# Query and key columns of the second attention block taken over high and low part at once, and hand-overs between stages put in another order

**Trace summary.** The page is one execution under the profiler, slowest core; times in us unless marked ns, Lnnn a source line. Parts: engine busy times, 40 slices in busy tenths (PEclk is TensorE's granted clock), DMA queues, the critical chain, the costliest instruction groups (busy, mean ns, idle before and its releaser), DMA issues.

```text
span 1234.7 us, 17865 instructions
## 1 busy us (share of the span) xinstructions
PE 1211.1 (98%) x6976; PEld 1053.5 (85%) x6976; DVE 942.8 (76%) x1269; ACT 673.0 (55%) x1064; POOL 138.6 (11%) x256
## 2 busy tenths in 40 slices
PE   7999999999999999999999999999999999999997
PEld 7889888888879888888888888888887888888886
DVE  6757699888866588998888798776666778677665
ACT  6656644444576777444446745344576455343445
POOL 4000330000120012000002200000207510000002
PEclk8999999999999999999999999999999999999999
DMA  8844376565445445665554575555455126655540
GB/s 249 243 139 138 119 247 201 192 204 190 152 153 171 137 140 174 213 206 180 177 198 163 170 239 185 192 180 185 145 171 170 59 80 229 205 190 186 196 145 35
DMA packets 149015, 214.52 MB, mean 174 GB/s; under 512 B 4410, under 2 KB 114428, under 8 KB 148932
## 3 DMA queue, kind: packets, MB, share of 16 engines
q1 hardware_dynamic: 145612, 205.39, 50.9%
q0 software_dynamic: 1632, 4.71, 1.4%
q10 hardware_dynamic: 1688, 3.28, 0.8%
HBM read 212.30 MB, written 1.06 MB: 173 GB/s over the span
## 4 chain that ended last, share of the span: by engine, by line
PE 90%; ACT 4%; DVE 3%; issue 1%; POOL 1%; DMA 0%; POOLq 0%; ACTq 0%; DVEq 0%
PE work L2304 24%; PE work L2307 12%; PE acc L1903 10%; PE acc L1904 10%; PE acc L1905 9%; PE work L1903 5%; PE work L1904 5%; PE work L1905 5%; PE work L2110 2%; ACT w_hi L693 2%; PE work L1925 2%; PE acc L2086 1%; PE work L2290 1%; PE work L2292 1%; PE work L2278 1%
## 5 line engine op out<-in xcount | busy, mean ns | idle before, releaser
L1236 DVE TENSOR_TENSOR w_lo<-raw,w_hi 128x2048 fp32r<-128x2048 f32 (+1 forms) x194 | 439.9, 2276 | 40.1 <-ACT w_hi L693 40.1
L693 ACT ACTIVATE w_hi<-raw 128x2048 fp32r<-128x2048 f32 x195 | 369.2, 1898 | 66.4 <-PE work L2307 60.2
L2304 PE MATMUL work<-hT_both,w_hi 128*128 128x512 f32 x1280 | 318.8, 391 | 0.0
L2304 PEld LDWEIGHTS work<-hT_both,w_hi 128*128 128x128 f32 x1280 | 234.8, 188 | 45.2
L2307 PEld LDWEIGHTS work<-hT_both,w_lo 128*128 128x128 f32 x1280 | 174.6, 190 | 12.5
L2307 PE MATMUL work<-hT_both,w_lo 128*128 128x256 f32 x1280 | 178.5, 282 | 0.0
L1903 PE MATMUL acc<-w_hi,aux_hi 128*128 128x512 f32 x400 | 157.9, 395 | 0.0
L1904 PE MATMUL acc<-w_lo,aux_hi 128*128 128x512 f32 x400 | 156.7, 392 | 0.0
L1905 PE MATMUL acc<-w_hi,aux_lo 128*128 128x512 f32 x400 | 155.8, 390 | 0.0
L1024 ACT ACTIVATE aux_hi<-Z 128x256 fp32r<-128x256 f32 x88 | 36.9, 419 | 193.7 <-DVE Z L1633 105.6
L1604 DVE TENSOR_REDUCE Z<-work 128x256 f32<-128x512 f32 x88 | 60.5, 688 | 90.9 <-PE work L2307 89.3
(11 more groups left out here) (256 smaller groups left out, 1811.1 us busy)
## 6 DMA issues: line engine op xcount, KB each, us to landing
raw<-in_ffn_w_in SPq DMA_DIRECT2D x44, 1024.0 KB, 5.1
raw<-in_ffn_w_out SPq DMA_DIRECT2D x22, 1024.0 KB, 5.1
raw<-in_w_gate SPq DMA_DIRECT2D x22, 1024.0 KB, 5.4
raw<-in_w_up SPq DMA_DIRECT2D x22, 1024.0 KB, 5.3
raw<-in_w_down SPq DMA_DIRECT2D x22, 1024.0 KB, 5.0
raw<-in_na_w_qkv SPq DMA_DIRECT2D x12, 1024.0 KB, 7.4
raw<-in_da_w_qkv SPq DMA_DIRECT2D x12, 1024.0 KB, 5.3
raw<-in_ple_w_gate SPq DMA_DIRECT2D x8, 1024.0 KB, 5.1
```

The source lines that it names most:

```text
L693: act.activation(w_hi[:, n % RING, 0:size], raw[:, n % RAW, 0:size], ACT.Copy).then_inc(hi_done, 1)
L1236: dve.tensor_tensor(w_lo[:, n % RING, 0:size], raw[:, n % RAW, 0:size], w_hi[:, n % RING, 0:size].bitcast(F32), ALU.subtract).then_inc(lo_ ...
L2304: pe.matmul(b.rearrange("p (e s) -> p e s", e=2), v[0][:, k, cols(c % 2)], hT_both[:, k, :, :], start=k == 0, stop=False)
```

**Starting point.**

| what | before |
|---|---|
| device time, median of 3 | 1236.28 us |
| the profiled execution's own time | 1236.42 us |
| its span in the profile | 1234.7 us |
| granted TensorE clock, mean | 0.997 |
| PE (matmul) busy | 1211.1 us, 98% |
| DVE (VectorE) busy | 942.8 us, 76% |
| ACT (ScalarE) busy | 673.0 us, 55% |
| POOL (GpSimd) busy | 138.6 us, 11% |
| share of PE in the chain that ended last | 90% |

**Computes.**

```python
def diff_attention(h, w_qkv, lam, subln_g, w_o, t5_table, lambda_init):
    q, k, v = jnp.split(h @ w_qkv, 3, axis=-1)      # (256 x 1024) @ (1024 x 3072)
    q = q.reshape(B, S, DA_HEADS, 2, DA_HEAD_DIM).transpose(0, 2, 3, 1, 4) * (DA_HEAD_DIM ** -0.5)
    k = k.reshape(B, S, DA_HEADS, 2, DA_HEAD_DIM).transpose(0, 2, 3, 1, 4)
    ...
        s = jnp.einsum('bhmqd,bhmkd->bhmqk', qb, k).astype(jnp.float32) + bias[None, :, None]
        a = jax.nn.softmax(s, axis=-1)
        w = a[:, :, 0] - lam_full * a[:, :, 1]
        return jnp.einsum('bhqk,bhkd->bhqd', w.astype(v.dtype), v)
    ...
    return o @ w_o

# first block:  for i in (0, 1): attention (neighbourhood, then differential), conv-GLU FFN,
#               gate = sigmoid(rms_norm(x) @ ple_w_gate); x = x + gate * (p @ ple_w_proj)
# second block: swiglu FFN, mixer (hgrn2 + latent attention), swiglu FFN, the same gate, final norm
```

**Patch.** In phase 3 each half column of queries or keys (128 outputs, 256 tokens) is now eight matmuls of high weight against both parts of the activations side by side (512 columns), then eight of low weight against the high part (256 columns). The two halves of the bank are added on VectorE by a reduction, where before ScalarE copied 256 columns. The rest of the diff moves calls: `feed`, `tile_parts`, `pre`, `gates`, `normed`, `added` and `turn_scales` at the ends of phases 2, 4, 5, 6 and 8 and inside phases 3 and 7, takes two waits out of GpSimd's program in phase 7, and gives phase 7 a scale row of its own (`rb7`).

```diff
-        rb = z(12504, 12760)
+        rb, rb7 = z(12504, 12760), gb[:, HGW + S:HGW + 2 * S]
...
                     for g in range(2):
                         evacuated(pool, G["cum"] + g)
-                    evacuated(pool, G["hq0"])
-                    evacuated(pool, G["hq1"])
                     fall(0)
...
             # ScalarE, end of phase 2
+                if ph == 2:
+                    gates(2, 1)
+                    pre(3, 0)
+                    feed(b + 6)
+                    gates(2, 2)
+                    gates(2, 3)
+                    tile_parts(3, 0, range(4))
+                    gates(2, 4)
+                    pre(3, 1, (0,))
+                    tile_parts(3, 0, range(4, 6))
+                    pre(3, 1, (1,))
+                    tile_parts(3, 0, range(6, 8))
+                    pre(3, 1, (2,))
+                    feed(b + 7)
+                    tile_parts(3, 1)
+                    return
...
             # ScalarE, attention3: all sixteen calls go
-                columns_out(3, 0)
-                columns_out(3, 1)
...
             # ScalarE, last steps of an FFN before a gate phase
-                        if i == 3:
-                            tile_parts(ph + 1, 0)
+                        if i >= 2:
+                            tile_parts(ph + 1, 0, range(4 * i - 8, 4 * i - 4))
                         g = pp_bank(ph + 1, i)
                         evac(g, pp[:, i // 2, (i % 2) * 512:(i % 2) * 512 + 512], bank(g))
-                        feed(nb + 4 if i else 0)
...
             # VectorE
+            def column3(n):
+                g, f = G[f"c3.{n}"], n // 4 * 2 + n % 2
+                full(dve, g)
+                if n // 2 % 2 == 0:
+                    v = bank(g).rearrange("p (e t c) -> p t c e", e=2, t=T)
+                    step, size = v.ap[2]
+                    src = bass.AP(v.tensor, v.offset + step * (size - 1), [v.ap[0], v.ap[1], [-step, size], v.ap[3]])
+                    dst = qT[:, f, :].rearrange("p (t c) -> p t c", t=T)
+                else:
+                    src, dst = bank(g).rearrange("p (e s) -> p s e", e=2), kT[:, f, :]
+                dve.tensor_reduce(dst, src, AX.X, ALU.add).then_inc(bank_free[g % WORK], 1)
+
             def attention3():
                 b = B[3]
                 feed(b + 6)
+                for n in range(4):
+                    column3(n)
                 scores(3, 0)
                 scores(3, 1)
+                column3(4)
                 weights(3, 0)
+                column3(5)
+                column3(6)
+                weights(3, 1)
                 feed(b + 7)
-                weights(3, 1)
+                column3(7)
...
             # TensorE
             def half_columns(ph, n):
-                v, g = slab(B[ph] + COLUMN_SLABS[ph][n // 2]), G[f"c{ph}.{n}"]
+                g, s = G[f"c{ph}.{n}"], B[ph] + COLUMN_SLABS[ph][n // 2]
                 b = open_bank(pe, g)
+                if ph == 3:
+                    hi, lo = [w[:, s % RING, :].rearrange("p (k n) -> p k n", k=KT) for w in (w_hi, w_lo)]
+                    pe.wait_ge(hi_done, s + 1)
+                    for k in range(KT):
+                        pe.matmul(b.rearrange("p (e s) -> p e s", e=2), hi[:, k, cols(n % 2)], hT_both[:, k, :, :],
+                                  start=k == 0, stop=False)
+                    pe.wait_ge(lo_done, s + 1)
+                    for k in range(KT):
+                        ins = pe.matmul(b[:, 0:S], lo[:, k, cols(n % 2)], hT_hi[:, k, :], start=False, stop=k == KT - 1)
+                    ins.then_inc(bank_full[g % WORK], 1)
+                    return
+                v = slab(s)
...
-                            if c == 0 and n == 12 and ph != 6:
+                            if c == 0 and n == 12:
                                 turn_scales(ph)
...
-                        if i == 3:
+                        if i == 2:
                             turn_x(ph + 1, 0)
```

More of the change, by code:

```diff
@@ L766, in scales_out @@
                 act.wait_ge(scales_full, UNSCALED.index(ph) + 1)
-                act.activation(rb, acc[:, 0, 0:S], ACT.Copy).then_inc(scales_ready, 1)
+                act.activation(rb7 if ph == 7 else rb, acc[:, 0, 0:S], ACT.Copy).then_inc(scales_ready, 1)
             def gated_end(ph):
@@ L798, in gated_end_unscaled @@
                 gates(ph, 4)
-                pre(ph + 1, 1, (0, 1))
+                pre(ph + 1, 1)
+                tile_parts(ph + 1, 1)
                 feed(b + 7)
-                tile_parts(ph + 1, 1)
-                pre(ph + 1, 1, (2,))
                 table(ACT.Silu)
@@ L931, in attention3 @@
                 values_out(3, 0, 1)
-                columns_out(3, 0)
-                columns_out(3, 1)
                 feed(b + 6)
-                columns_out(3, 2)
-                columns_out(3, 3)
                 feed(b + 7)
                 unit_exps(3, 0)
-                columns_out(3, 4)
                 unit_exps(3, 1)
-                columns_out(3, 5)
-                columns_out(3, 6)
                 weights_turned(3, 0)
                 feed(b + 8)
-                columns_out(3, 7)
                 head_squares(3, 0)
@@ L957, in attention3 @@
                 head_squares(3, 2)
-                columns_out(3, 8)
                 head_squares(3, 3)
                 feed(b + 11)
-                columns_out(3, 9)
                 feed(b + 12)
-                columns_out(3, 10)
                 output_parts(3, 0)
-                columns_out(3, 11)
                 feed(b + 14)
-                columns_out(3, 12)
                 unit_exps(3, 4)
                 unit_exps(3, 5)
-                columns_out(3, 13)
-                columns_out(3, 14)
                 weights_turned(3, 4)
                 feed(b + 15)
-                columns_out(3, 15)
                 head_squares(3, 4)
@@ L980, in attention3 @@
                 weights_turned(3, 6)
-                feed(b + 16)
                 weights_turned(3, 7)
@@ L1008, in ffn @@
                     if c % 2 == 0:
-                        feed(b + 3 * j + (3 if c or kind == "glu" else 4))
+                        feed(b + 3 * j + (3 if c else 4))
                     elif c < FT - 1:
@@ L1017, in ffn @@
                     if c % 2 == 0:
-                        feed(b + 3 * j + (4 if c or kind == "glu" else 5))
+                        feed(b + 3 * j + (4 if c else 5))
                     elif c == FT - 1:
@@ L1154, in mixer @@
                 decay(4)
-                feed(b + 16)
                 decay(5)
                 decay(6)
+                feed(b + 16)
                 act.wait_ge(dec_in, len(LEVELS))
@@ L1369, in gated_end @@
                 b = B[ph] + 1
+                if ph == 2:
+                    add_gated(2, 0)
+                    add_gated(2, 1)
+                    feed(b + 5)
+                    normed(3, 0)
+                    feed_half(0)
+                    tile_parts(3, 0, range(4))
+                    add_gated(2, 2)
+                    add_gated(2, 3)
+                    tile_parts(3, 0, range(4, 6))
+                    add_gated(2, 4)
+                    feed_half(1)
+                    tile_parts(3, 0, range(6, 8))
+                    normed(3, 1)
+                    tile_parts(3, 1)
+                    return
                 add_gated(ph, 0)
@@ L1534, in attention3 @@
                 feed(b + 10)
+                column3(8)
                 scaled_outputs(3, 0)
+                column3(9)
+                column3(10)
+                output_parts(3, 0)
                 feed(b + 11)
-                output_parts(3, 0)
+                column3(11)
                 scores(3, 4)
-                feed(b + 12)
+                column3(12)
                 scores(3, 5)
                 weights(3, 4)
+                column3(13)
+                feed(b + 12)
+                column3(14)
+                column3(15)
+                weights(3, 5)
                 feed(b + 13)
-                weights(3, 5)
                 feed(b + 14)
@@ L1548, in attention3 @@
                 weights(3, 7)
-                feed(b + 16)
+                feed(b + 15)
                 scaled_outputs(3, 1)
+                feed_half(0)
                 output_parts(3, 1)
+                feed_half(1)
                 feed(b + 18)
@@ L1621, in ffn @@
                     if c == 0:
-                        feed(b + (4 if kind == "ffn" else 3))
+                        feed(b + 4)
                     if c >= 2:
@@ L1650, in ffn, with added @@
                     feed(nb + 2)
-                def added(t):
-                    for q in range(2):
+                def added(t, qs=range(2)):
+                    for q in qs:
                         dve.wait_ge(down_done, d0 + FT - 1 + 2 * t + q)
@@ L1661, in ffn @@
                     post_scaled(ph, 1)
-                    tile_parts(ph + 1, 0, range(4))
+                    tile_parts(ph + 1, 0, range(2))
                     post_added(ph, 1)
```

(20 more changed lines are left out.)

**Estimate beforehand.** TensorE was taken to bound the kernel, in phase 3 and at nearly all hand-overs. The sum was 1236.3 - 1.5 + 0.5 - 2.0 = 1233.3 us, with a range of 1229.0 to 1238.0 us.

**Effect.** New time over old: 1.0075, so slower.

| what | before | after |
|---|---|---|
| device time, median | 1236.28 us | 1245.04 us (1244.92 to 1246.75, 4 runs) |
| ratio to before, 95% interval | | 1.0075 [1.0063, 1.0087] |
| the profiled execution's span | 1234.7 us | 1243.3 us |
| granted TensorE clock, mean | 0.997 | 0.992 |
| PE busy | 1211.1 us | 1213.5 us |

The account below looks back on a forecast made before the run.

Parts of the forecast that it names:

- TensorE bounds the kernel, and the streamed columns stay 768 a step, so the wide form saves 1.5 us: Phase 3 half columns on TensorE: a wide pair takes 0.346 us against 0.36 us for three matmuls; 1.5 us saved.
- 16 reductions of 0.69 us add 11 us to VectorE and take 6 us off ScalarE: Phase 3: VectorE gains 16 reductions, 11.0 us in all; ScalarE loses 16 copies of 0.379 us, 6.1 us.
- 0.5 us of new waits: Phase 3: VectorE has room on average and banks are needed again three matmul groups later; 0.5 us charged.
- The strongest way to a slower time: Phase 3: reductions queue ahead of score and weight steps, costing TensorE 0.69 us per head, nothing won at hand-overs; 1240.3 us.
- The hand-overs give 2 us: Between phases: the new order touches about six hand-overs, 0.3 us each, 2 us won in all.

**Why the prediction was wrong.**

**The main cause.** The slowdown comes from where VectorE's slab conversions (`feed`) stand in its program for the second attention block, and not from the wide matmuls or from the reductions. With all sixteen reductions kept and only the late feeds (with one `weights` call and ScalarE's one feed) put back to the places that they had before, the kernel took 1229.9 us against 1245.0 us. With VectorE's late feeds kept and no reduction at all, it took 1243.8 us, against 1231.2 us with the same old matmuls and the feeds in their old places. The first pair shows that the reductions alone do not cause the loss, the second that the order suffices for 12.6 us of it; the rest, up to 2.5 us, needs both.

**How a late feed costs so much.** A raw slab lies in one of three buffers, which is refilled only when VectorE has subtracted it. A feed put 5 us later (429.1 in place of 424.4 us) delayed a DMA (431.4 in place of 426.7 us); ScalarE, which had that slab ahead of the exponentials, idled 5.8 us; VectorE waited for the exponentials; and the next feed, behind that wait in VectorE's program, left TensorE without its low part for 4.5 us. With ScalarE's exponentials moved ahead of the slab and nothing else the time fell from 1245.0 to 1240.8 us, so this link is shown. The Trainium skill, page "PSUM — Partial Sum Buffer", section "Engine vs sequencer instructions", says that the queues of ScalarE and VectorE are strict FIFO; the traces agree, in that each subtraction ran only after the waiting instruction ahead of it.

**Step by step.**
- *TensorE bounds the kernel, and the streamed columns stay 768 a step, so the wide form saves 1.5 us*: right in mechanism and about right in size. The sixteen half columns took TensorE 47.2 us before and 46.0 us with the feeds in their places, 1.2 us less.
- *16 reductions of 0.69 us add 11 us to VectorE and take 6 us off ScalarE*: right (0.686 us each, 10.8 us in all), and of little weight for the time.
- *0.5 us of new waits*: this is the step that failed. It was argued from VectorE's mean load (11.9 of 15 us) and from the distance at which a bank is needed again. Both are true and neither is the question. VectorE's program for the phase had been reordered, and what each moved feed released was not followed: the next DMA, and through it ScalarE and VectorE again. The second attention block, from its first scores on, took 14.7 us more of span where 0.5 us was charged; of it 4.5, 2.8 and 2.9 us are single new waits of TensorE; most of the rest fits the dips of the clock, by the estimate below. Even with the feeds in their places 1.0 us of new wait stayed, ahead of one head's scores, so that the wide form nets about 0.2 us and not the 1.0 us of the forecast (335.4 against 335.6 us from the start of the first FFN to that of the second).
- *The strongest way to a slower time*: the forecast had the reductions queue ahead of scores and weights, 0.69 us for each of eight heads, 1240.3 us. It named the right engine and the wrong item, and the time came out beyond it. What stood in the way were a slab conversion of 2.28 us placed behind a wait, and, with the first two feeds put forward, two conversions in one piece (4.48 us) ahead of the scores.
- *The hand-overs give 2 us*: right in sign, sized too small. With the second attention block wholly as before, the rest of the change took 1231.2 against 1235.9 us, 4.7 us less. In the changed kernel's trace most of it lies between the start of the first gated FFN and that of the second (4.9 us less), which takes in the mixer's two ends; the forecast had counted 0.3 us for each of six from one window's idle time. Which of the moved calls wins it was not tried.

**How the parts add.** From the changed kernel's 1245.0 us: the first two late feeds put forward give back 7.1 us, the next two with one `weights` call 3.1 us, those at the end of the phase 4.9 us, together 15.1 us. That leaves 1229.9 us, 5.9 us under the kernel before on the same chip (1235.8 us): 4.7 us of it come from the hand-overs. Of the 1.3 us between 1231.2 us, with this phase as before, and 1229.9 us the wide form explains only about 0.2 us; 0.8 us lie in the traces ahead of 142 us, where the kernels do not differ.

**The clock.** After the 4.5 us wait the granted clock of TensorE fell: the window 445 to 455 us had 0.85 of full speed on average, that of 455 to 465 us 0.83, a mean of the levels of 2.4 and 1.2 GHz, and eight of the 256-column products took 1.89 us there and not 1.11. The records have three dips to half the clock in this phase, of 3.4 us each, at 444.6, 458.3 and 489.0 us, within 1 us of the ends of the three new waits, and none in this phase in the run with all feeds in place. The Trainium skill, page "TensorE: Matmul & The Clock Gate", section "HAM oscillation — how this bites in real kernels", describes a matmul loop that waits for a DMA in each turn and then starts the next batch at the lower clock. The trace agrees: behind the first wait it is 1.89 in place of 1.11 us. What the dips alone cost was not measured by itself. An estimate from the timeline: in the dip behind the second wait the 512-column products start 0.43 us apart, after it 0.23 us, so 3.4 us of dip cost about 1.6 us, and three of them some 4.8 us beside the 10.2 us of waits.

**What to carry to other kernels.**

Where a buffer ring feeds several engines, look in a diff first for a producer's call that moved behind a wait: follow what its release starts (the DMA, the engine that waits for it, and back) before adding up durations. An engine's mean load says nothing about that; the sign in a trace is a stretch in which all engines and the DMA are less busy at once. Added work on a half-idle engine can cost little (11 us of reductions left one wait of 1.0 us here) if the calls that others wait for stay ahead of it.

**What the runs showed of the hardware that was not expected.**

- Waits of TensorE of 1.9 to 5.6 us, in a kernel that otherwise keeps it busy 98% of the time, mostly came with a dip to half the clock. The traces of the changed kernel, of the two with some feeds put forward, of the one with the exponentials moved and of the one with the late feeds alone have eleven of them in the second attention block: nine came with a dip of 3.4 or 6.8 us that began at most 1.6 us before or after the end of the wait, and two, of 1.9 and 3.0 us, with none. Such a wait costs more than its length, but by how much can't be told from the length: one of 2.8 us had a dip of 3.4 us in one kernel and of 6.8 us in another.
- Where the last feeds were moved back in part, the runs of one kernel spread more: 1236.1 to 1240.4 us with the first two forward, 1233.8 to 1235.9 us with the next two also, against 1229.5 to 1230.2 us with all in place. The profiles of both spreading kernels have a dip of 3.4 us behind a wait of 1.5 us at the entry into the second attention block (at 363.5 us); the changed kernel and the other four have that wait and no dip there. Whether that makes the spread was not tried.
